# Layer 1's chain: the first 128 keys' scores amid the last expert sum, and a new order of halves, keys, values and condition columns

### What does this kernel compute?

```python
k, v = jnp.split(modulate(rmsnorm(x, g), shift, scale) @ w_kv, 2, axis=-1)   # x: the stream after layer 0
k = apply_rope(k.reshape(B, S, N_KV_HEADS, HEAD_DIM), cos, sin)
...
s = jnp.einsum('bnqkgd,bnjkd->bnkgqj', q, kb).astype(jnp.float32) * (HEAD_DIM ** -0.5)
s = jnp.where(mask[None, :, None, None, :, :], s, NEG_INF)
m = jnp.maximum(jnp.max(s, axis=-1, keepdims=True), sink)
p = jnp.exp(s - m)
p = p / (jnp.sum(p, axis=-1, keepdims=True) + jnp.exp(sink - m))
o = jnp.einsum('bnkgqj,bnjkd->bnqkgd', p.astype(vb.dtype), vb)
x = x + gate * (o @ w_o)                  # then peer(): routing, 128 rows of u_tab and of v_tab for each token
cond = silu(c) @ w_cond + b_cond          # 16 vectors of 1024; every layer's shift, scale and gate
```

### Which lines change?

The scores of the first 128 keys and their masking, maximum included, are taken out of the chain and put amid the last expert sum of layer 0; the chain keeps the scores of the 32 own keys. The own keys and values leave their accumulator in two halves, keys first, in two banks, and the rotary of the own keys no longer waits for the values. The value products go through both halves of the output's partitions for one part of the keys before they go on to the next part. The second half of the expert queries is copied by VectorE instead of ScalarE. The condition columns are dealt out anew: fewer in a row between the own norm and the own keys (4 for 6), and between the softmax and the `w_o` product (10 for 13), with single ones and a five elsewhere.

```diff
@@ -942,8 +942,10 @@
             tokens_out(SEEN - 1, SUM_BANKS, *summed(SEEN - 1))
             part_norm(2, OWN)
             act.wait_ge(*done("w_kv"))
-            nc.scalar.copy(y_tok[:, 0:512], bank[KV_BANK][:, :]).then_inc(s_kvparts, 1)
-            values_out(1, OWN, (s_kvown, 1), KT_BANK)
+            for half in range(2):
+                nc.scalar.copy(y_tok[:, half * 256:half * 256 + 256], bank[KV_BANK][:, half * 256:half * 256 + 256])\
+                    .then_inc(s_kvparts, 1)
+            values_out(1, OWN, (s_kvown, 2), TURN_BANK)
             keys_out(1, OWN)
             act.wait_ge(s_sm, 1)
             for kv in range(4):
@@ -958,8 +960,7 @@
             tokens_out(SEEN, TOK_BANKS, *done("w_o"))
             part_norm(3, OWN)
             act.wait_ge(*done("peer_q1"))
-            for half in range(2):
-                nc.scalar.copy(q_tok[:, half * 512:half * 512 + 512], bank[half][:, :]).then_inc(s_pqtok, 1)
+            nc.scalar.copy(q_tok[:, 0:512], bank[0][:, :]).then_inc(s_pqtok, 1)
             scores_out(SEEN)
             exp_gates(SEEN)
             gelu_experts(SEEN)
@@ -1363,9 +1364,10 @@
             def keys_turned(part, width, ready, src):
 
                 dve.wait_ge(*ready)
-                dve.wait_ge(s_vtok, part + 1)
                 if part:
                     dve.wait_ge(s_kt, part)
+                else:
+                    dve.wait_ge(s_vtok, 1)
                 rotated(bank[src][0:width, 0:256], 4, width, part, [(k_rot[0:width, :, i], s_krot) for i in range(2)])
 
 
@@ -1398,6 +1400,14 @@
                 for cc in (c1, c2, c3):
                     do(v.scalar_tensor_tensor(angle[:, 1], angle[:, 2], -cc, angle[:, 1], ALU.mult, ALU.add))
                 v.tensor_scalar(angle[:, 0], angle[:, 1], 3.1415925, -3.1415925, ALU.min, ALU.max).then_inc(s_rang, 1)
+
+            def masked_scores(part, width):
+
+                dve.wait_ge(s_s, part + 1)
+                do(v.scalar_tensor_tensor(
+                    probs[:, :, part * P:part * P + width],
+                    bank[TOK_BANKS[part]][:, 0:4 * width].rearrange("p (a b) -> p a b", a=4), 0.125,
+                    masks[:, part * P:part * P + width].unsqueeze(1).broadcast_to([P, 4, width]), ALU.mult, ALU.add))
 
             def queries_turned():
 
@@ -1455,48 +1465,50 @@
 
 
             late_columns(PHASE_COLS[SEEN - 1])
-            late_columns(3)
-            late_columns(3)
+            late_columns(6)
+            masked_scores(0, P)
+            do(v.tensor_reduce(rowm, probs[:, :, 0:P], axis=AX.X, op=ALU.max))
+            do(v.tensor_tensor(rowm, rowm, sinks, ALU.max))
             half_out(SEEN - 1, SUM_BANKS, *summed(SEEN - 1))
+            late_columns(1)
             x_update(SEEN - 1, window(SEEN - 1), 5)
             part_squares(window(SEEN - 1), OWN, SEEN)
             part_root(2, window(SEEN - 1), OWN)
 
             dve.wait_ge(s_kv, 1)
             part_modulate(KVN, h_kv[:, :, 0:OWN], OWN, s_hkv)
-            late_columns(6)
+            late_columns(4)
             keys_turned(1, OWN, (s_kvown, 1), KT_BANK)
 
 
-            for half in range(2):
-                dve.wait_ge(s_s, half + 1)
-                st.add(v.scalar_tensor_tensor(
-                    probs[:, 2 * half:2 * half + 2], bank[6 + half][:, 0:2 * KEYS_N].rearrange("p (a b) -> p a b", a=2),
-                    0.125, masks.unsqueeze(1).broadcast_to([P, 2, KEYS_N]), ALU.mult, ALU.add))
-            st.sync()
-            do(v.tensor_reduce(rowm, probs[:], axis=AX.X, op=ALU.max))
-            do(v.tensor_tensor(rowm, rowm, sinks, ALU.max))
+            late_columns(1)
+            masked_scores(1, OWN)
+            do(v.tensor_reduce(nrowm, probs[:, :, P:KEYS_N], axis=AX.X, op=ALU.max))
+            do(v.tensor_tensor(rowm, rowm, nrowm, ALU.max))
             st.add(v.tensor_scalar(nrowm, rowm, -1.0, None, ALU.mult))
             st.sync()
             v.tensor_tensor(esink, sinks, rowm, ALU.subtract).then_inc(s_sm, 1)
+            late_columns(1)
             dve.wait_ge(s_p, 5)
             do(v.tensor_tensor(rsum, rsum, esink, ALU.add))
             do(v.reciprocal(rsum, rsum))
             v.tensor_tensor(probs[:], probs[:], rsum.unsqueeze(2).broadcast_to([P, 4, KEYS_N]), ALU.mult)\
                 .then_inc(s_pn, 1)
-            late_columns(5)
-
-            late_columns(3)
+            late_columns(7)
             cond_bias(4)
             scales(FFN1)
             st.sync()
-            late_columns(5)
+            late_columns(3)
             half_out(SEEN, TOK_BANKS, *done("w_o"))
+            late_columns(1)
             x_update(SEEN, window(SEEN), 8)
             part_squares(window(SEEN), OWN, SEEN + 1)
             part_root(3, window(SEEN), OWN)
             part_modulate(FFN1, hT[:, :, window(SEEN)], OWN, s_hf)
-            late_columns(4)
+            late_columns(5)
+            dve.wait_ge(*done("peer_q1"))
+            v.tensor_copy(q_tok[:, 512:1024], bank[1][:, :]).then_inc(s_pqtok, 1)
+            late_columns(1)
             dve.wait_ge(s_pqt, 1)
             v.tensor_copy(qT[:, :, window(SEEN)], bank[TURN_BANK][:, 0:KC * OWN].rearrange("p (a t) -> p a t", a=KC))\
                 .then_inc(s_pqev, 1)
@@ -1508,7 +1520,7 @@
             dots(SEEN, lambda s: late_columns(s % 4 // 3 if s >= 16 else 0))
             weigh(SEEN)
             for a in range(0, EXPERT_SLOTS, 8):
-                late_columns((2, 3, 3, 2)[a // 8])
+                late_columns((2, 3, 2, 2)[a // 8])
             cond_bias(5)
             scales(FINAL)
             st.sync()
@@ -1809,8 +1821,10 @@
                         last = mm(bank[KV_BANK][at:at + OWN, :], h_kv[:, n, 0:OWN], rows[:, i * 512:i * 512 + 512],
                                   start=n < QUAD, stop=n >= KC - QUAD)
                     last.then_inc(s_used, 1)
-                pe.wait_ge(s_kvparts, 1)
-                mm(bank[KT_BANK][0:OWN, :], select, y_tok[:, 0:512], start=True, stop=True).then_inc(s_kvown, 1)
+                for half in range(2):
+                    cols = slice(256 * half, 256 * half + 256)
+                    pe.wait_ge(s_kvparts, half + 1)
+                    mm(bank[(KT_BANK, TURN_BANK)[half]][0:OWN, cols], select, y_tok[:, cols], start=True, stop=True)                        .then_inc(s_kvown, 1)
 
             def turn_keys(part, width):
 
@@ -1821,6 +1835,17 @@
                     last = nc.tensor.transpose(bank[KEY_BANKS[part]][:, kv * width:kv * width + width],
                                                k_rot[0:width, kv].rearrange("p a b -> p (a b)"), ident[0:width, 0:width])
                 last.then_inc(s_kt, 1)
+
+            def key_scores(part, width):
+
+                pe.wait_ge(s_ktev, part + 1)
+                for kv in range(4):
+                    for r in range(2):
+                        rows = slice(64 * r, 64 * r + 64)
+                        last = mm(bank[TOK_BANKS[part]][rows, kv * width:kv * width + width],
+                                  q_own[rows, 2 * kv:2 * kv + 2], kT[rows, kv, part * P:part * P + width],
+                                  start=True, stop=True)
+                last.then_inc(s_s, 1)
 
             def group_of(n, half):
 
@@ -1857,6 +1882,8 @@
                         pe.wait_ge(s_qrot, 4)
                         pe.wait_ge(s_xup, 3)
                         turn(q_tok, bank[TURN_BANK], s_qt)
+                    if s == 12 and g == 4:
+                        key_scores(0, P)
                 return meanwhile
 
             for g in range(SEEN):
@@ -1883,15 +1910,7 @@
             turn_keys(1, OWN)
 
 
-            pe.wait_ge(s_ktev, 2)
-            pe.wait_ge(s_qtev, 1)
-            for kv in range(4):
-                for r in range(2):
-                    rows = slice(64 * r, 64 * r + 64)
-                    last = mm(bank[SUM_BANKS[kv // 2]][rows, (kv % 2) * KEYS_N:(kv % 2) * KEYS_N + KEYS_N],
-                              q_own[rows, 2 * kv:2 * kv + 2], kT[rows, kv], start=True, stop=True)
-                if kv % 2:
-                    last.then_inc(s_s, 1)
+            key_scores(1, OWN)
             pe.wait_ge(s_pn, 1)
             pe.wait_ge(s_vtok, 2)
             for kv in range(4):
@@ -1900,11 +1919,11 @@
             last.then_inc(s_pt, 1)
             pe.wait_ge(s_ptev, 2)
             for kv in range(4):
-                for r in range(2):
-                    out = bank[SCORE_BANK][64 * r:64 * r + 64, kv * 64:kv * 64 + 64]
-                    cols = slice(64 * r, 64 * r + 64)
-                    mm(out, vN[:, 0, kv * 64:kv * 64 + 64], pT[0][:, kv, cols], start=True, stop=False)
-                    last = mm(out, vN[0:OWN, 1, kv * 64:kv * 64 + 64], pT[1][0:OWN, kv, cols], start=False, stop=True)
+                for part, width in ((0, P), (1, OWN)):
+                    for r in range(2):
+                        last = mm(bank[SCORE_BANK][64 * r:64 * r + 64, kv * 64:kv * 64 + 64],
```

(2 more changed lines are left out.)

### What did one profiled run look like?

How to read it: one execution, slowest core, us unless ns; L and a number is a source line. 1 busy time by engine, 2 the same in 40 slices (tenths; PEclk the granted TensorE clock), 3 DMA queues, 4 the chain that set the end, 5 groups by cost and what they waited for, 6 DMA issues and landing times.

```text
span 1059.4 us, 9109 instructions; the slowest of 8 cores (951.3 to 1059.4 us)
## 1 busy us (share of the span) xinstructions
PE 628.1 (59%) x3040; PEld 316.1 (30%) x3040; DVE 610.3 (58%) x1353; ACT 136.1 (13%) x256; POOL 509.1 (48%) x451
## 2 busy tenths in 40 slices
PE   4898999979201990098109830287147876700487
PEld 1587778977200320021003110122011123300112
DVE  7894443566567517770786354951991037697901
ACT  6463000121200100010001100000000012210000
POOL 3024002110767667864876643675786200068870
PEclk9687665798555785599659965599567865655698
DMA  8838657897999999999999999999989967999894
GB/s 281 289 100 239 200 183 210 263 326 255 308 321 323 327 330 326 327 321 324 317 320 318 321 338 334 327 324 333 325 284 321 325 221 229 294 297 322 285 299 162
DMA packets 87823, 305.88 MB, mean 289 GB/s; under 512 B 13152, under 2 KB 13792, under 8 KB 87392
## 3 DMA queue, kind: packets, MB, share of 16 engines
q0 software_dynamic: 60128, 216.56, 63.4%
q1 hardware_dynamic: 26928, 88.02, 25.1%
q10 hardware_dynamic: 720, 0.71, 0.2%
HBM read 305.12 MB, written 0.13 MB: 288 GB/s over the span
## 4 chain that ended last, share of the span: by engine, by line
DMA 36%; PE 34%; issue 13%; DVE 10%; POOL 5%; ACT 2%; SPq 0%; POOLq 0%; DVEq 0%
DMA big<-u_tab,big 21%; DMA big<-v_tab,big 13%; PE upper L1753 10%; PE lower L1535 5%; POOL big L685 5%; PE lower L1620 3%; PE upper L1662 3%; PE inner L1630 2%; PE lower L1588 2%; DVE pT_before L1299 2%; DMA big<-w_cond 1%; DVE big L1299 1%; PE upper L1659 1%; PE inner L1576 1%; PE inner L1557 1%
## 5 line engine op out<-in xcount | busy, mean ns | idle before, releaser
L1753 PE MATMUL upper<-big 128*32 128x512 f32 x768 | 302.4, 687 | 327.3 <-DVE big L1309 293.6
L685 POOL DMA_INDIRECT big<-u_tab,big x192 | 232.1, 1209 | 249.4 <-DVE big L1279 133.8
L685 POOL DMA_INDIRECT big<-v_tab,big x192 | 231.5, 1206 | 88.4 <-issue 43.7
L1753 PEld LDWEIGHTS upper<-big 128*32 128x32 f32 x768 | 71.0, 119 | 547.5 <-DVE big L1309 295.7
L1299 DVE SCALAR_TENSOR_TENSOR big<-big 128x1024 bf16<-128x1024 f32 x96 | 117.4, 1223 | 154.0 <-DMA big<-u_tab,big 153.1
L1299 DVE SCALAR_TENSOR_TENSOR pT_before<-big 128x1024 bf16<-128x1024 f32 x96 | 117.6, 1225 | 40.8 <-DMA big<-u_tab,big 40.1
L518 POOL DMA_DIRECT2D big<-w_cond x28 | 15.1, 541 | 120.1 <-PE inner L1630 65.3
L1535 PE MATMUL lower<-big,ring 128*128 128x160 f32 x384 | 66.8, 340 | 6.7 <-ACT big L730 4.8
L1535 PEld LDWEIGHTS lower<-big,ring 128*128 128x128 f32 x384 | 63.2, 221 | 11.1 <-DMA ring<-peer_wq 5.0
L1317 DVE COPY big<-upper 128x512 f32<-128x512 f32 x2 | 1.4, 692 | 105.0 <-PE upper L1753 105.0
L888 ACT COPY big<-upper 128x512 f32<-128x512 f32 x10 | 5.5, 588 | 253.6 <-PE upper L1753 253.6
(11 more groups left out here) (305 smaller groups left out, 799.3 us busy)
## 6 DMA issues: line engine op xcount, KB each, us to landing
cring<-w_cond SPq DMA_DIRECT2D x34, 512.0 KB, 9.1
big<-w_cond POOLq DMA_DIRECT2D x28, 512.0 KB, 9.9
cond_late<-w_cond SPq DMA_DIRECT2D x28, 512.0 KB, 9.3
big<-w_cond SPq DMA_DIRECT2D x22, 512.0 KB, 8.1
ring<-w_in SPq DMA_DIRECT2D x8, 512.0 KB, 5.5
ring<-w_glu SPq DMA_DIRECT2D x8, 512.0 KB, 5.3
ring<-w_out SPq DMA_DIRECT2D x8, 512.0 KB, 8.1
ring<-peer_wq SPq DMA_DIRECT2D x8, 512.0 KB, 9.9
```

What stands on the lines that cost most here:

```text
L685: nc.gpsimd.indirect_dma_start(gathered[:, n % GATHERS], None, (U_TAB if table == "u" else V_TAB)[g // SEEN], bass.IndirectOffsetOnAxis(id ...
L1753: done = mm(bank[SUM_BANKS[half]][part, :], spread[:, g % 2, s], gathered[:, k, half * 512:half * 512 + 512], start=s < QUAD, stop=s >= EX ...
```

### How fast was the old version?

| what | value |
|---|---|
| median of 3 runs (lowest to highest) | 1049.71 us (1036.39 to 1057.8) |
| span of the profiled execution, slowest core (6) | 1059.4 us |
| spans of the 8 cores | 951.3 to 1059.4 us |
| busy in the span: PE, DVE, ACT, POOL | 628.1, 610.3, 136.1, 509.1 us |
| HBM traffic over the span | 305.88 MB at 289 GB/s |
| stretch 861.80 to 887.00 us: PE, DVE, ACT busy; DMA; granted TensorE clock | 11.83, 16.09, 6.68 us; 0.51; 0.53 |
| stretch 887.00 to 904.00 us: PE, DVE, ACT busy; DMA; granted TensorE clock | 14.65, 16.08, 1.99 us; 0.81; 0.54 |
| stretch 904.00 to 943.00 us: PE, DVE, ACT busy; DMA; granted TensorE clock | 16.14, 27.67, 7.67 us; 0.89; 0.62 |

### Faster or slower?

New time over old: 0.9931, so faster.

| what | before | after |
|---|---|---|
| median of 21 runs each | 1047.31 us | 1040.45 us |
| lowest to highest | 1036.39 to 1067.21 us | 1032.44 to 1057.42 us |
| ratio after/before, with its 95% interval | | 0.9931 [0.9904, 0.9958] |
| span of the profiled execution, slowest core | 1059.4 us (core 6) | 1030.9 us (core 5) |

The account below looks back on a forecast made before the run. No engine or transfer was taken to bound the kernel here, but a chain of short steps from layer 0's last sum to layer 1's first gather. Its terms summed to 6.7 us saved, giving 1043 us, between 1031 and 1053.

Parts of the forecast that it names:

- the last layer's gathers: Behind the chain, filling the DMA queues: should simply start and end earlier by the summed 6.7 us.
- Own keys before own values: Layer 1's own-key product and rotary: half the product, no copy of the values, four columns for six; 1.6 us saved.
- Scores and softmax: Score product to first exponential, 4.4 us: product, mask and maximum shrink with 32 instead of 160 keys; 1.5 us saved.
- the first 128 keys' scores: Moved amid layer 0's last expert sum, where TensorE and VectorE wait for gathers; claimed to cost nothing.
- Value products: Sixteen products at 0.4 us each, 6.6 us: alternating halves should let two overlap; half, 3.2 us saved.
- The condition columns: Ten instead of thirteen beside a path 3.2 us shorter should fit in gaps; a little may be lost to DMA waits.
- Expert queries: Two copies of the expert queries, 1.08 us one after the other, run side by side; 0.4 us saved.
- The way to the other side: Columns wait for DMA and hold the copy behind w_o, scores amid the sum delay gathers; gain eaten, about 1056 us.

### Why the prediction came true in time, and where its reasons did not

The forecast was 1043 us, 6.7 us off, and no change beyond 2%. Measured were 1040.45 us and a ratio of 0.9931 (0.9904 to 0.9958), 7.2 us (4.4 to 10.1). That the two savings lie 0.5 us apart is in part luck: one term of the sum was too small, another right for a wrong reason, and the interval is wide.

**The main cause.** Between layer 0's last expert sum and layer 1's first gather runs a chain of dependent steps, and the change made it 8.1 us shorter: 57.9 to 49.8 us, the mean of two cores. What it gains or loses passes to the end one to one, within the noise: with the value products done eight times, the chain grew by 23.4 us and the kernel by 24.8 us (give or take 4.5). From the chain's end to the end of the span 136.1 us passed before and 135.5 us after, the mean of the same cores, so the last layer's gathers moved ahead with the chain's end and kept their length, as forecast.

**Own keys before own values: 1.6 us forecast, 1.8 us measured.** The stage went from 14.13 to 12.36 us. Before, the values' copy and six columns of VectorE ended at the same moment ahead of the rotary; that taking away only one of the two would have left the other follows from this, but no run tried it.

**Scores and softmax: 1.5 us forecast, 2.4 us measured; this term was sized too small.** From the start of the score product to the first exponential the saving was 4.42 - 2.36 = 2.06 us: the product went from 2.40 to 1.07 us and the mask and maximum behind it from 2.0 to 1.3 us. The rest of the 2.4 us lies in the steps between the rotary and that product, the turn of the keys among them: 0.63 us before and 0.43 us after on core 5. That the first 128 keys' scores would cost nothing amid the last sum held within what the traces can tell, though not for the reason given, that TensorE waits for gathers there: it went into them straight from the sum's products. But the stretch that holds the sum, from ScalarE's last step ahead of it to its copy behind it, took 75.3 us in two kernels without them and 75.6 us in the mean of six with them.

**Value products: 3.2 us forecast, 3.16 us measured, and the wrong reason.** The prediction said that alternating halves would let two products overlap. The profile before already spoke against it: there the half changed after every second product, and all sixteen stood 0.40 us apart. What held them back was the change of tile shape, 128x64 for the first 128 keys and 32x64 for the own ones, with every single product. With all products of one shape in a row in one half, a product took 0.19 us; with halves alternating as well, 0.13 us; in the order of the change, which pairs two of a shape, 0.41 us for the pair. The estimate of "half" was met by luck: the change pairs products of equal shape, and it is that which counts, not the pairing of halves. The right reason would have shown more: with one change of shape instead of seven the stage took 2.27 us, not 3.45.

The Trainium skill, TensorEngine Tiling (Array Packing), Tiling Modes, says that changing the tiling mode, and not just the tile, drains TensorE. The spacings agree with it: 0.40 us between products of alternating shape against 0.13 to 0.19 us between those of one shape, all at a granted clock of 0.50, the 1.2 GHz level.

**The condition columns, VectorE's filler work: forecast to "fit in gaps", with a little lost to DMA.** On the four cores that end last they fitted, and nothing was lost: in their chains no wait of VectorE names a DMA. (On one of the other four, which ends 54.9 us before the slowest, columns waited 2.8 us for it: the loss that the forecast feared is there, where it costs nothing.) But the prediction treated the new dealing of columns as neutral, and it is a condition. With the new value order alone, and thirteen columns still between the softmax and the copy behind `w_o`, the value products took 3.45 us but the chain stayed at 58.3 us (mean of cores 4 to 7). On core 4 TensorE was done with the `w_o` product at 874.2 us and VectorE came to its copy at 876.35, behind its columns; TensorE's next products then ran 3.62 us at a granted clock of 0.50, the 1.2 GHz level, instead of 2.20 us at 0.85. The ten columns of the change leave 0.6 to 1.3 us of slack ahead of that copy instead, less than a column's 1.15 us on three of the four cores.

**Expert queries: 0.4 us forecast.** The two copies now run side by side, and TensorE waits 0.85 us for them instead of 1.23 us: 0.38 us. The stage around them lost 0.75 us in the mean of cores 4 and 5. On core 4 it lost 0.39 us, which is these copies. On core 5 it lost 1.11 us, and 0.70 us of that is one group of sixteen products behind the copies, which ran 2.67 us at a granted clock of 0.70 before and 1.97 us at 1.00 after. On core 4 the same products took 1.97 us before and after, so this part is not shown to be an effect of the change.

**The way to the other side, 1056 us,** needed the columns to wait for DMA and the scores amid the sum to hold up gathers. Neither is in the profile of the cores that end last to an extent that matters: no column of theirs waited, and the stretch of the last sum took 75.6 us with the scores of the first 128 keys in it and 75.3 us without. Up to some 1 us lost there is not ruled out.

What stays open is how the 7.2 us divide between the terms in time: the stages show it for the chain, but the changed kernel with only the value products put back into their old order came out at 0.9931 (0.9887 to 0.9975), too wide to tell 3 us.

### What carries over to other kernels?

Where TensorE runs many small products, sort them by tile shape before thinking of halves or banks: with a change of shape at every product each cost 0.40 us, with one change in sixteen 0.19 us, or 0.13 us where the halves alternate as well. When a step of a chain is made shorter, count the filler work that stands in program order beside it: thirteen fillers of 1.15 us fitted a path of 16 us and, when it became 13 us long, left next to none of the gain on three of the four cores looked at. And a busy engine shows no wait, so look for a consumer that starts late without an idle time before it.

### What did the runs show of the hardware that was not expected?

At a granted clock of 0.50, products of 128x64 and 32x64 in turns start 0.40 us apart whether or not the half of the array changes too; of one shape they start 0.19 us apart in one half and 0.13 us apart in alternating halves. With the new value order alone, a TensorE idle time that grew from 0.8 to 2.89 us was followed on core 4 by a granted clock of 0.50 instead of 0.85, and by sixteen products in 3.62 instead of 2.20 us: a late copy cost 2.1 us by itself and another 1.4 us in the product behind it. On core 5 of the same run 3.89 us of idling were followed by 0.67 and 2.79 us, so the length of the idle time alone does not tell what follows.
